# VectorE's order in the attention loop: copies of values and gates behind the next unit's scaling, and unit 8 scaled ahead of the bias of unit 9

## The diff under test

Only the order of VectorE's instructions changes. The copy of the values of units 2 and 3 and of the first gate products goes from the end of `s = 4` to the end of `s = 5`, behind `normalise(6)`; that of units 4 and 5 and of the second gate products from `s = 6` to `s = 7`; that of units 6 and 7 from `s = 8` to `s = 9`, with nothing between its old and new place. At `s = 7`, `normalise(8)` comes ahead of `add_bias(9)` and `shift(9)`.

```diff
             for s in range(UNITS):
                 take_fill(s + 1)
+                if s == UNITS - 3:
+                    normalise(s + 1)
                 if s + 2 < UNITS:
                     add_bias(s + 2)
                     shift(s + 2)
-                if s + 1 < UNITS:
+                if s + 1 < UNITS and s != UNITS - 3:
                     normalise(s + 1)
-                if s in (1, 2) or (s > 2 and s % 2 == 0):
+                if s in (1, 2):
                     take_values(s - 1)
-                if s in GATES_AT:
-                    take_gates(GATES_AT.index(s))
+                elif s % 2 and s > 4:
+                    take_values(s - 2)
+                if s - 1 in GATES_AT:
+                    take_gates(GATES_AT.index(s - 1))
```

## What the kernel has to compute

```python
def _mixer_a(u, v, ln_g, ln_b, w_s, b_s):
    u = jax.nn.gelu(u)
    v = _layernorm(jax.nn.gelu(v), ln_g, ln_b)
    ...
    gate = jnp.einsum('hij,bnjhd->bnihd', w, v) + b_s.T[None, None, :, :, None]
    return u * gate.reshape(bsz, seq, D_A)

def _mixer_b(q, k, v, rel_bias):
    ...
    s = jnp.einsum('bnqhd,bnkhd->bhnqk', q, kb).astype(jnp.float32) * (HEAD_DIM ** -0.5)
    ...
    s = jnp.where(valid[None, None, :, None, :], s + bias[None, :, None], NEG_INF)
    p = jax.nn.softmax(s, axis=-1).astype(vb.dtype)
    o = jnp.einsum('bhnqk,bnkhd->bnqhd', p, vb)
    ...

        if layer % 2 == 0:
            proj = h @ w_in[i]
            u_a, v_a, q_b, k_b, v_b = jnp.split(proj, split_pts, axis=-1)
            y_a = _mixer_a(u_a, v_a, a_ln_g[i], a_ln_b[i], a_ws[i], a_bs[i])
            y_b = _mixer_b(q_b, k_b, v_b, b_rel[i])
            x = x + jnp.concatenate([y_a, y_b], axis=-1) @ w_out[i]
```

## Baseline

| what | value |
|---|---|
| time, median of 3 runs | 451.62 us (451.4 to 452.33) |
| the profiled execution | 452.94 us, its slowest core's span 451.1 us |
| spans of the 8 cores | 447.2 to 451.1 us |
| granted TensorE clock, core 5 (the slowest) / the others | 0.994 / 0.996 to 0.999 |
| busy: PE / DVE / ACT | 436.0 us (97%) / 316.2 us (70%) / 273.7 us (61%) |
| the attention loop | from about 97.5 us to 137.5 us |
| chain that ended last | PE 88%, DVE 4%, DMA 3%, issue 2%, ACT 2% |

### One profiled run, no edit

One profiled execution on the slowest core, in us unless ns is written; L12 is line 12 of the kernel. 1 busy time (PEld: TensorE's weight loads), 2 busy tenths in 40 slices (PEclk: granted clock), 3 DMA queues, 4 the chain that ended last, 5 costly groups with the idle time before them and its releaser, 6 DMA issues.

```text
span 451.1 us, 7916 instructions; the slowest of 8 cores (447.2 to 451.1 us)
## 1 busy us (share of the span) xinstructions
PE 436.0 (97%) x3158; PEld 359.9 (80%) x3158; DVE 316.2 (70%) x537; ACT 273.7 (61%) x423; POOL 2.1 (0%) x11
## 2 busy tenths in 40 slices
PE   8999999999989999999999999999989999999994
PEld 7989888888689777767787676999876778889883
DVE  2679574054727868697588743789946989988982
ACT  4754340413677586666476534589845998878962
POOL 1000000000000000000000000000000000000000
PEclk9999999999999999999999999999989999999998
DMA  7989996053205798886589999865505999999941
GB/s 176 319 262 295 300 340 230 1 186 107 82 1 158 230 261 283 267 259 174 169 270 314 342 302 334 263 251 194 183 1 182 299 342 328 346 338 336 340 194 46
DMA packets 20068, 104.96 MB, mean 233 GB/s; under 512 B 2496, under 2 KB 5440, under 8 KB 8896
## 3 DMA queue, kind: packets, MB, share of 16 engines
q1 hardware_dynamic: 19888, 104.45, 71.7%
q10 hardware_dynamic: 144, 0.00, 0.0%
HBM read 103.93 MB, written 0.52 MB: 232 GB/s over the span
## 4 chain that ended last, share of the span: by engine, by line
PE 88%; DVE 4%; DMA 3%; issue 2%; ACT 2%; SPq 1%; DVEq 0%; ACTq 0%
PE ps L689 14%; PE ps L693 13%; PE ps L690 13%; PE ps L536 8%; PE ps L834 8%; PE ps L717 7%; PE ps L652 4%; DMA wring<-in_w_mix 3%; PE ps L490 2%; PE ps L863 2%; PE ps L630 2%; PE ps L552 2%; PE ps L934 2%; PE ps L702 1%; PE ps L607 1%
## 5 line engine op out<-in xcount | busy, mean ns | idle before, releaser
L1432 DVE TENSOR_TENSOR w_lo<-wring,w_hi 128x1024 fp32r<-128x1024 f32 (+1 forms) x144 | 162.6, 1163 | 33.3 <-ACT w_hi L1050 31.1
L1050 ACT ACTIVATE w_hi<-wring 128x1024 fp32r<-128x1024 f32 (+1 forms) x144 | 142.0, 1017 | 54.3 <-PE ps L693 49.4
L689 PE MATMUL ps<-w_hi,h_hi 128*128 128x512 f32 (+1 forms) x188 | 71.7, 381 | 0.0
L693 PE MATMUL ps<-w_hi,h_lo 128*128 128x512 f32 (+1 forms) x188 | 69.9, 372 | 0.0
L690 PE MATMUL ps<-w_lo,h_hi 128*128 128x512 f32 (+1 forms) x188 | 69.8, 371 | 0.0
L689 PEld LDWEIGHTS ps<-w_hi,h_hi 128*128 128x128 f32 x188 | 35.4, 188 | 8.5 <-issue 2.5
L693 PEld LDWEIGHTS ps<-w_hi,h_lo 128*128 128x128 f32 x188 | 35.4, 188 | 6.3
L690 PEld LDWEIGHTS ps<-w_lo,h_hi 128*128 128x128 f32 x188 | 35.5, 189 | 5.6
L689 PE MATMUL ps<-w_hi,a_hi 128*128 128x512 f32 x88 | 35.6, 405 | 0.0
L693 PE MATMUL ps<-w_hi,a_lo 128*128 128x512 f32 x88 | 34.7, 395 | 0.0
L690 PE MATMUL ps<-w_lo,a_hi 128*128 128x512 f32 x88 | 34.7, 394 | 0.0
(11 more groups left out here) (238 smaller groups left out, 667.2 us busy)
## 6 DMA issues: line engine op xcount, KB each, us to landing
wring<-in_w_up SPq DMA_DIRECT2D x40, 1024.0 KB, 10.2
wring<-in_w_dn SPq DMA_DIRECT2D x22, 1024.0 KB, 12.8
wring<-in_w_mix SPq DMA_DIRECT2D x13, 1024.0 KB, 16.8
wring<-in_w_conv SPq DMA_DIRECT2D x8, 1024.0 KB, 10.5
wring<-in_w_up_last SPq DMA_DIRECT2D x8, 512.0 KB, 9.0
wring<-in_w_proj SPq DMA_DIRECT2D x4, 1024.0 KB, 6.3
x_raw<-in_x_band SPq DMA_DIRECT2D x8, 352.0 KB, 11.4
bias<-in_near SPq DMA_DIRECT2D x1, 1024.0 KB, 17.6
```

What stands on the lines that cost most here:

```text
L689: pe.matmul(into, x_hi, w_hi[:, buf, cols], start=start, stop=False)
L693: return pe.matmul(into, x_lo, w_hi[:, buf, cols], start=False, stop=stop)
L1050: se.activation(w_hi[:, buf, 0:words], unit_in(j), ACT.Copy).then_inc(hi_ready, 1)
L1432: ve.tensor_tensor(w_lo[:, buf, 0:words], unit_in(j), w_hi[:, buf, 0:words].bitcast(F32), ALU.subtract).then_inc(lo_ready, 1)
```

## Timing with the edit

About level: a run takes 0.29% less time than it did.

The kernel with the change takes 450.14 us, the median of 20 runs, beside 451.48 us for the kernel before (20 runs): a ratio of 0.9971, 95% interval 0.9963 to 0.998. That is 1.34 us, 0.3%, faster; the interval runs from 0.9 to 1.7 us, so it just reaches the 0.2% that the chances took as the bound between faster and the same. In two of the 20 runs after the change the cores of one die were granted a lower clock (478.9 and 512.22 us); the ratio leaves them out, and without them the median is 450.0 us.

A forecast was written before the change was run, and what follows sets the result against it. The prediction took TensorE to carry the chain through the loop and whole span, held up twice by VectorE; 0.64 + 0.70 = 1.34 us off 451.62 gave 450.3 us, range 449.4 to 451.6.

The forecast's parts named there:

- the chances: For the whole kernel: 0.66 for faster, 0.28 for the same (within 0.2%), 0.06 for slower.
- The first gain: Attention loop, last pair's scores: with both copies later, unit 7's bias runs earlier and TensorE's 0.64 us idle goes.
- The second gain: Attention loop, transpose of unit 8: scaled ahead of the last bias, it waits only for ScalarE's copy of unit 7; 0.70 us.
- The new limit: Transpose of unit 8 follows ScalarE's copy of unit 7, at 124.95 us by the old clock, 124.31 with the first gain.
- The margin named as the thinnest: Moved copy of the values of units 4 and 5: done by about 124.6 us, its bank wanted again at about 125.0.
- The slack of some 3 us: Later bias of unit 9 delays only its transpose, behind the early output products, with some 3 us of slack.
- The gain reached the end: Behind the loop TensorE stays the chain and its progress releases weight loads, so all 1.34 us reach the end.
- The feared fall of the clock: Strongest way to end slower: a denser loop brings another granted-clock dip of some 2.5 us, giving 452.8 us.

## Review

### Why the prediction was right in its sum, and what it left out of its second half

The main cause of the 1.34 us is that VectorE's copies of the values and gate products no longer stand, behind a wait for TensorE, ahead of work that TensorE will need next. With all copies moved and nothing else, the stretch from the first head pair's scores to the last output products (the loop stretch) took 35.41 us, as with the whole change; before it took 36.75. The other part of the change, the scaling of unit 8 put ahead of the bias of unit 9 (the swap below), adds nothing once the copies are moved. The first copies below are those of the values of units 2 and 3 and of the first gate products, which move from `s = 4` to `s = 5`; the second copies are those of the values of units 4 and 5 and of the second gate products, which move from `s = 6` to `s = 7`.

1. The first gain was put at 0.64 us: VectorE had the bias of unit 7 to do and stood behind the gate copy, while TensorE had to wait for that bias before the last pair's scores. Right in its mechanism, slightly small. With only the first copies moved, the scores came 0.70 us earlier and the loop stretch fell from 36.75 to 36.04 us. The idle time that the trace shows ahead of these scores before the change, 0.64 us, begins at the modelled end of the transposes; from start to start the transposes and the wait took 1.40 us before and the transposes alone take 0.70 after, so 0.70 is what is won.

   VectorE stood there with ready work behind the gate copy. The Trainium skill, "PSUM — Partial Sum Buffer", section "Engine vs sequencer instructions", says that the queues of ScalarE and VectorE are strict first in, first out. The traces agree: before (core 5), the bias of unit 7 started at 118.64 us, after the 0.49 us gate copy of 118.23, though the scaling of unit 5 had ended at 117.28; with the copies behind it (core 1), it started at 119.80 us, where that scaling is shown to end at 119.88, so nothing lay between them.

2. The second gain was put at 0.70 us and ascribed to the scaling of unit 8 being done ahead of the bias of unit 9, so that TensorE's transpose would wait for ScalarE's copy of unit 7 instead. The new limit was right and the size nearly so (0.60 us). The attribution missed: the swap is enough for this gain but not needed for it. The step that went wrong is to call unit 8 ready before ScalarE's copy because it is scaled ahead of the last bias: this prices the swap against the order before, in which the second gate copy still stood ahead of the bias, and leaves out that the change moves that copy as well. Two routes lead to the same limit. With only the second copies moved, and the scaling in its old place, the distance from the last pair's scores to that transpose fell from 6.14 to 5.54 us and the loop stretch by 0.63 us, to 36.12; with only the scaling moved the distance fell to 5.54 us too, and the loop stretch to 36.21 us. In the kernel with all copies moved and no swap, the scaling ended at 123.79 us and the copy at 124.53, so 0.74 us were to spare with the bias still in front. In the whole change the swap contributes nothing to the loop; alone, its loop stretch is 0.09 us longer than with the second copies alone, which its trace puts down to the later bias of unit 9, for which ScalarE then waits 0.72 us.

3. The size of the second gain missed by 0.10 us: the transpose was expected to start 0.04 us behind the end of ScalarE's copy, a distance taken from no row, and it starts 0.14 us behind it. In the trace after the change (core 1) the copy ended at 126.80 us and the transpose started at 126.94. That the copy is the limit was shown directly: with one more copy ahead of it on ScalarE, the transpose came 0.60 us later and the loop stretch grew from 35.41 to 36.01 us.

4. The terms' errors, +0.06 and -0.10 us, nearly cancelled, with 0.02 us won behind them and the rest in rounding; hence the sum of 1.34 us matches by luck as well as by reading. It was 1.34 us in the loop on all eight cores (within 0.01). That the median times differ by the same 1.34 us is luck too, as their interval runs from 0.9 to 1.7 us.

5. The margin named as the thinnest, the value copy of units 4 and 5 ahead of the next use of its bank, was put at 0.4 us and held with 0.70: after the change (core 1) the copy ended at 126.91 us (it started at 126.63 and took 0.28), and the products that reuse its bank started at 127.61. The slack of some 3 us expected for the later bias of unit 9 was there too: on the same core the scaling of unit 9 ended at 128.45 us and its transpose, which comes behind the early output products, started at 132.18.

6. The gain reached the end, as forecast. The medians differ by 1.34 us (ratio 0.9971, 0.9963 to 0.998), and the time from the loop's last products to the end of the span, a median of 310.9 us over the cores before and 310.3 us after, shows nothing given back, within a scatter between cores of 309.6 to 313.4 us before. The feared fall of the clock did not come with the change: in the profiled executions the slowest core's mean granted clock was 0.994 before and 0.993 after.

What stays open: the time of the kernel with only the copies moved was not measured on a chip with a full clock. On the slower ones it was 485.48 us beside 487.07, and 492.79 beside 493.7; that it equals the whole change rests on the equal loop stretch. Nor was the value copy moved without the gate copy of the same step: that it is the gate copy that held the bias back is read from the trace before the change, where it is the later of the two and starts after 0.38 us of waiting for TensorE's gate products.

### What to carry to other kernels

Here VectorE, waiting for TensorE at the head of its queue, held back everything behind it, and TensorE then waited for that work in turn. So a copy whose result nobody needs yet belongs behind the work that the bottleneck engine needs next; look for an idle stretch of the helper followed by an idle stretch of the bottleneck. To price a reordering, list all that the waiting instruction needs and see what comes second latest: once the latest is out of the way, moving it further brings nothing. When a change makes two moves at once, each has to be priced with the other in place, or a part that does nothing gets the credit. Count a removed wait from start to start of the bottleneck's instructions, not by the idle figure alone.

### What the runs showed of the hardware

TensorE started its transpose 0.14 to 0.15 us after the end of ScalarE's copy that it waited for, and 0.06 us after the end of the VectorE scaling (125.59 to 125.65 us before). Two ScalarE copies of 128x640 in a row started 0.60 us apart though each shows as 0.70 us, so one more of them cost 0.60. And the waits that the change removes are not hidden by a lower clock: on cores 4 to 7 of the slower chip, whose granted clock was 0.81 in the stretch from 100 to 138 us, the distance between the last two pairs of scores was 5.43 us with the first copies moved and 6.02 us without, still 0.59 us; from the transpose of unit 6 to that of unit 8 it was 4.85 us with the second copies moved and 5.33 us without, still 0.48 us (there the clock was 0.81 up to 143 us).
